# Token tile outermost in the TensorE turns between sub-layers of a six-layer transformer stack

## What was changed

In both functions the token tile is the outer loop: tile 0 of all eight channel blocks into the four banks, then tile 1. The waits for the banks are taken ahead of tile 0's first write to each; a bank is marked as turned after its tile 1 part. The same matmuls and transposes are issued, into the same places.

```diff
         def to_cols(key, rows, first_bank):
-            for b in range(KT // 2):
-                bk = first_bank + b
-                bank_wait(bk)
-                for j in range(2):
-                    k = 2 * b + j
-                    for t in range(TT):
-                        w.wait_ge(*at("diag", key, t))
-                        step = mm(bank(bk)[:, (2 * j + t) * P:(2 * j + t + 1) * P], rows[:, t, k * P:(k + 1) * P], diag[:, t, :], True, True)
-                step.then_inc(*mark("cols_turned", key, b))
-                freed[bk] = ("cols_hi", key, b)
+            for t in range(TT):
+                w.wait_ge(*at("diag", key, t))
+                for k in range(KT):
+                    bk = first_bank + k // 2
+                    if t == 0 and k % 2 == 0:
+                        bank_wait(bk)
+                    step = mm(bank(bk)[:, (2 * (k % 2) + t) * P:(2 * (k % 2) + t + 1) * P], rows[:, t, k * P:(k + 1) * P], diag[:, t, :], True, True)
+                    if t == TT - 1 and k % 2:
+                        step.then_inc(*mark("cols_turned", key, k // 2))
+                        freed[bk] = ("cols_hi", key, k // 2)
 
         def turn_cols(key, x_key, first_bank):
-            for b in range(KT // 2):
-                bk = first_bank + b
-                bank_wait(bk)
-                for j in range(2):
-                    k = 2 * b + j
-                    for t in range(TT):
-                        w.wait_ge(*at("x", x_key, t, k // 4))
-                        step = e.transpose(bank(bk)[:, (2 * j + t) * P:(2 * j + t + 1) * P], x_rows[:, t, k * P:(k + 1) * P], ident[:, :])
-                step.then_inc(*mark("cols_turned", key, b))
-                freed[bk] = ("cols", key, b)
+            for t in range(TT):
+                for k in range(KT):
+                    bk = first_bank + k // 2
+                    w.wait_ge(*at("x", x_key, t, k // 4))
+                    if t == 0 and k % 2 == 0:
+                        bank_wait(bk)
+                    step = e.transpose(bank(bk)[:, (2 * (k % 2) + t) * P:(2 * (k % 2) + t + 1) * P], x_rows[:, t, k * P:(k + 1) * P], ident[:, :])
+                    if t == TT - 1 and k % 2:
+                        step.then_inc(*mark("cols_turned", key, k // 2))
+                        freed[bk] = ("cols", key, k // 2)
```

## The computation

```python
for i in range(DEPTH_2):
    h = rmsnorm(x, g[0])
    ...                      # y = the attention of this layer, of h
    x = x + rmsnorm(y, g[1])
    y = sqrelu_mlp(rmsnorm(x, g[2]), mlp_w1[i], mlp_w2[i])
    x = x + rmsnorm(y, g[3])
    x = x + jax.nn.sigmoid(x @ ple_gate_w[i]) * (p[i] @ ple_w[i])
```

## Baseline

| | before |
|---|---|
| median of 3 runs | 2535.11 us |
| profiled execution | 2534.26 us, span 2532.4 us |
| PE busy | 2318.1 us (92%) |
| PE weight load busy | 1937.0 us (76%) |
| DVE busy | 1354.0 us (53%) |
| ACT busy | 1123.4 us (44%) |
| mean granted TensorE clock | 0.938 of full |
| PE idle until a diagonal (L1730) | 31.0 us, 8 times |
| PE idle until a residual half row (L1717, L2296), line 535 | 30.8 us, 16 times |

### Profiler output for the unedited kernel

How to read it: one execution, slowest core, us unless ns; L and a number is a source line. 1 busy time by engine, 2 the same in 40 slices (tenths; PEclk the granted TensorE clock), 3 DMA queues, 4 the chain that set the end, 5 groups by cost and what they waited for, 6 DMA issues and landing times. The chain is left out here.

```text
span 2532.4 us, 30454 instructions
## 1 busy us (share of the span) xinstructions
PE 2318.1 (92%) x12832; PEld 1937.0 (76%) x12832; DVE 1354.0 (53%) x1779; ACT 1123.4 (44%) x1571; POOL 120.2 (5%) x234
## 2 busy tenths in 40 slices
PE   5669999998878999989999989998998999989998
PEld 1247877776648988779978879887867997868986
DVE  4464354453455555655556756545445555565554
ACT  4245342343554444444535555444334444354442
POOL 1010000000200000010002000001000000000000
PEclk7788999999899999989999999999958999989999
DMA  8743353452214555335556305655502555524562
GB/s 301 166 166 100 123 177 117 150 182 84 97 63 133 184 195 175 131 104 183 184 168 188 117 20 171 191 190 172 167 1 88 183 185 176 184 91 139 187 194 100
DMA packets 222865, 375.13 MB, mean 148 GB/s; under 512 B 6866, under 2 KB 145370, under 8 KB 222602
## 3 DMA queue, kind: packets, MB, share of 16 engines
q1 hardware_dynamic: 216970, 354.56, 43.0%
q0 software_dynamic: 5760, 18.64, 2.8%
HBM read 370.03 MB, written 3.15 MB: 147 GB/s over the span
## 5 line engine op out<-in xcount | busy, mean ns | idle before, releaser
L1696 DVE TENSOR_TENSOR raw_split<-raw,hi 128x2048 fp32r<-128x2048 f32 x337 | 766.7, 2290 | 514.0 <-ACT hi L1182 513.9
L1182 ACT ACTIVATE hi<-raw 128x2048 fp32r<-128x2048 f32 x337 | 638.1, 1910 | 452.3 <-PE psum L459 330.6
L459 PE MATMUL psum<-hcols_split,hi 128*128 128x256 f32 (+1 forms) x4128 | 815.3, 298 | 6.4 <-DVE hcols_split L1746 3.4
L459 PEld LDWEIGHTS psum<-hcols_split,hi 128*128 128x128 f32 x4128 | 664.2, 193 | 33.1 <-issue 8.4
L459 PE MATMUL psum<-hcols_split,raw_split 128*128 128x256 f32 (+1 forms) x2064 | 611.8, 296 | 0.0
L459 PE MATMUL psum<-hi,work_split 128*128 128x512 f32 x1856 | 574.9, 389 | 0.0
L459 PEld LDWEIGHTS psum<-hcols_split,raw_split 128*128 128x128 f32 x2064 | 397.6, 193 | 9.5
L459 PEld LDWEIGHTS psum<-hi,work_split 128*128 128x128 f32 x1856 | 348.5, 188 | 72.1
L459 PE MATMUL psum<-raw_split,work_split 128*128 128x512 f32 x928 | 361.1, 389 | 0.0
L459 PE MATMUL psum<-hi,hcols_split 128*128 128x512 f32 (+1 forms) x1024 | 316.8, 390 | 20.0 <-DVE hcols_split L2074 12.0
L459 PE MATMUL psum<-work 128*128 128x256 f32 (+6 forms) x852 | 206.7, 403 | 43.3 <-DVE hcols_split L1823 17.8
(11 more groups left out here) (292 smaller groups left out, 1564.2 us busy)
## 6 DMA issues: line engine op xcount, KB each, us to landing
raw<-in_mlp_w SPq DMA_DIRECT2D x128, 1024.0 KB, 5.4
raw<-in_w_ada SPq DMA_DIRECT2D x48, 1024.0 KB, 5.5
raw<-in_w_mlp_in SPq DMA_DIRECT2D x32, 1024.0 KB, 5.6
raw<-in_w_mlp_out SPq DMA_DIRECT2D x32, 1024.0 KB, 5.1
raw<-in_da_w_in SPq DMA_DIRECT2D x24, 1024.0 KB, 5.2
raw<-in_ple_gate_w SPq DMA_DIRECT2D x16, 1024.0 KB, 4.8
raw<-in_fox_w_in SPq DMA_DIRECT2D x12, 1024.0 KB, 5.3
raw<-in_nsa_w_in SPq DMA_DIRECT2D x10, 1024.0 KB, 5.2
```

The source lines that it names most:

```text
L459: return e.matmul(out_, lhs, rhs, start=start, stop=stop, skip_group_check=True)
L1182: act(hi[c % HI_SLOTS][:, :], raw[c % RAW_SLOTS][:, :], ACT.Copy).then_inc(*mark("chunk_hi", c))
L1696: e.tensor_tensor(twin(r), r, h.bitcast(F32), subtract).then_inc(*mark("chunk_lo", c))
```

## Expected

It took the time to be set by when each turn's first bank is whole, then by ScalarE's pace. 2535.1 - 2 (transposing turns) + 6 (diagonal turns), a little off for the clock, gave 2539 us, range 2533 to 2544.

## On the chip

The kernel needs nearly the same time, 0.28% more.

The kernel became slower by about a quarter of a per cent: 2541.06 us median (2539.36 to 2546.01, 10 runs) against 2534.97 us (2531.29 to 2537.27, 10 runs); ratio 1.0028, 95% interval [1.0019, 1.0038]. In a later comparison on one chip it took 2542.72 us against 2534.35 us, ratio 1.0029 [1.0018, 1.0040].

A forecast was written before the change was run, and what follows sets the result against it.

The forecast's parts named there:

- its largest term: Five turns by diagonal matrices: the first bank needs ten products after the first diagonal, losing 6 to 7 us in all.
- its two smaller ones: Transposing turns gain some 2 us; a clock that idles less takes a little more off the total.
- The size of that loss: Diagonal turns: about 2 us lost in layer 0's first, some 1.2 us in one, 1 to 1.5 us in three others.
- Nothing catches up: Diagonal turns: ScalarE takes two pairs of up to 1.02 us per bank, longer than TensorE, so the delay stays.
- About nine transposing turns gain 0.2 us each: Transposing turns not behind a gate: first bank needs two transposes after tile 1's half arrives, not three; some 2 us gained.
- A clock that idles less: TensorE's clock over the kernel: idles less after the change, taking a little off the summed time.

## Afterwards

### Why the prediction was right on the time, and where its steps failed

The forecast was 2539 us, somewhat slower, in a range of 2533 to 2544; it came to 2541.1 us. Its largest chance, 0.50, lay on a change within 0.2%, and the change was 0.28%. The sum was near because its largest term was; its two smaller ones were off, and that they came to little is a cancelling that the forecast had not seen.

**The main cause.** The five turns by diagonal matrices make ScalarE's first pass over the columns late by 7.7 us in all (7.70 and 7.75 us in two traces of the whole change). Tile 0's eight products, about 0.4 us each at half clock, are put ahead of tile 1's first two, and the second diagonal is only 0.8 to 1.7 us behind the first; so the first bank needs ten products where it needed four, and all behind it moves with ScalarE. With these five turns put back and the transposes left changed, the kernel took 2534.1 us against 2534.8 us before; with these five alone changed it took 2537.9 us against 2534.8 us, and 2539.74 us against 2534.35 us in a second comparison. With tile 0 ahead by only four channel blocks the five turns lost 0.84 us. That kernel took 2531.1 us, which is less than before, and the turns don't explain why.

**The size of that loss** was forecast as 6 to 7 us: 2 us in the first turn (measured 1.96), 1.2 us in the last (0.70 and 0.75), 1 to 1.5 us in each of the others (1.27 to 2.38). The mechanism was right, and its total somewhat small. The second turn was mis-sized: TensorE was still in earlier products, partly at half clock, when the first diagonal came, and the turn started 2.1 us after it. In the third and fourth turn the size rests on the clock that they met: 1.3 to 1.4 us were lost at a granted clock of 0.60 to 0.62, and 2.0 us at 0.50 with the diagonal turns alone changed.

**"Nothing catches up"** (after the first bank, what is late stays late) held in the traces of the whole change up to the fifth turn: 7.40 and 7.37 us of the loss were left there. It failed in part in the kernel's time. With the diagonal turns alone changed, the turns lost 7.4 to 7.5 us, but the kernel ended 3.1 and 5.4 us late (ratios 1.0015 [1.0006, 1.0024] and 1.0020 [1.0012, 1.0029]). One place where an early loss can be made up is seen in the old order: TensorE's own turn ends after the first bank's columns are ready, and the product waits for that. At the fifth turn of before VectorE's part of the first bank was done at 790.25 (789.56 plus 0.69), and the product started at 791.99, just as the last products with the diagonals ended. From the first diagonal to this product it was 8.10 us (791.99 less 783.89), and with the whole change 7.26 us (800.13 less 792.87), though ScalarE started 0.75 us later. The rows of before:

```profile
789.56 0.69 DVE L1734 TENSOR_TENSOR hcols_split<-work,hcols_split 128x512 fp32r<-128x512 f32 x1 [3.71 <-ACT hcols_split L1238]
...
791.99 0.48 PE L459 MATMUL psum<-hcols_split,hi 128*128 128x256 f32 x2
```

How much of the difference that makes is not shown.

**"About nine transposing turns gain 0.2 us each"** (2 us in all, for a first bank that needs one transpose less) is the step that failed. It priced the first bank alone and took each turn's gain as the same. Between the blocks the turn gained just that (0.19 us), but the turns are of three kinds:

- Ahead of a gate product the gain was up to six times that. Before, 15 transposes lay on TensorE's own path between tile 1 and the product; now eight do. At half clock (0.22 us a transpose) that is 1.1 us, at full clock 0.1 us. Three of four turns took 1.2 to 1.3 us less in the first trace of the whole change, and the fourth took 0.8 us more, with a lower clock behind it (0.61, before 0.75). With these four alone changed the kernel took 2531.5 us against 2534.8 us.
- Ahead of an MLP the turn itself gained 0.1 to 0.5 us, and three of four then lost 1.0 to 1.5 us up to the next residual half row, as the granted clock in the first 5 us of products was 0.71, 0.50 and 0.50, where it had been 1.00, 0.79 and 0.81.
- Behind a gate product nothing changed (0.03 us and less), as forecast: there ScalarE waits for the last half row.

The twelve turns together came to nothing alone (2534.1 against 2534.8 us, ratio 0.9997 [0.9988, 1.0005]).

**"A clock that idles less"**, a small gain in the forecast's sum, did not come: the mean granted clock was the same, 0.937 to 0.938 by the median of the runs, and it fell where it costs most. In the turn ahead of the first of these MLPs the granted clock was indeed higher: 0.94 from 1127.0 to 1132.4 us, where before had 0.72 from 1117 to 1123 us. But it then fell in the products. Before, in the same place, it was 1.00 from 1123 to 1128 us; after it was 0.72 from 1132.4 to 1137.4 us. Windows of before and then of after (length; busy us of PE, PEld, DVE, ACT and POOL; granted clock; DMA share and GB/s):

```profile
1117.00:1123.00 6.00, 3.29 (x18) 3.17 (x17) 3.46 (x7) 2.89 (x8) 1.73 (x4) 0.72 0.82 248
1123.00:1128.00 5.00, 5.00 (x43) 4.99 (x42) 2.01 (x5) 4.89 (x8) 1.29 (x4) 1.00 0.53 174
```

```profile
1127.00:1132.40 5.40, 2.40 (x18) 1.72 (x17) 3.29 (x6) 2.74 (x8) 1.73 (x4) 0.94 0.74 230
1132.40:1137.40 5.00, 5.00 (x32) 5.00 (x33) 2.05 (x6) 4.89 (x8) 1.29 (x4) 0.72 0.68 224
```

A stretch at half clock did no harm in this turn, where ScalarE sets the pace; in the products TensorE does. That the new order of the transposes brings the fall is shown: in three traces with it the granted clock in these 5 us was 0.71 or less behind the turn between the blocks and the first three MLP turns, and with the old order it was 0.78 or more. What moved it was argued, not isolated: TensorE was busy for 3.29 of 6.00 us in the turn and for 2.40 of 5.40 us now, and it stands still for 1.05 us just ahead of the product, where before it did not, because it has finished its transposes. The Trainium skill, TensorE: Matmul & The Clock Gate, section What's actually happening, has the gate follow how busy TensorE has lately been, on a beat of its own that does not start anew with the kernel; the traces agree in that the fall came behind the idle stretch and at places that differ between runs of equal code (behind the first MLP turn 0.71 in one execution of the whole change and 0.50 in the other).

**Still open.** The whole change stood 3 us above the diagonal turns alone in both comparisons, though the transposes alone cost nothing. In both traces of the whole change 2.0 us were lost between the fifth turn and the last residual half rows, where the transposes alone gained 0.7 us; 1.6 us of it lie in the last layer's attention. In its last 65 us TensorE was busy for 51.5 us with the 237 matmuls that took 49.2 us before (granted clock 0.79, before 0.81, and 0.89 with the transposes alone). Where the clock falls differs in those traces, and no run here separates that. Open too is why the kernel with the diagonal turns by four blocks took 3.7 us less than before.

### What to carry to other kernels

Ask which piece the next engine can start on, and count what is put ahead of it: filling a wait of 1 us with work of 3 us delays that piece by about the rest. The right amount is what fits into the wait: eight blocks ahead cost 7.5 us over five turns, four blocks 0.84 us, and in the one turn with a wait of 1.7 us four blocks gained 0.4 us. Where an engine must finish its own queue before it comes to the next product, moving work into its wait pays, as it did ahead of the gate products: 1.1 us in a turn whose transposes ran at half clock, 0.1 us at full clock. The same edit can do both in one kernel, so it is to be judged turn by turn.

### What the runs showed of the hardware

- With code that is the same up to that point, the first diagonal came between 1.18 us earlier and 3.67 us later than in the trace of before, and the fifth turn's columns up to 2.3 us earlier with the early distance taken off (the kernel with the gate turns alone changed). A difference of 2 us in one trace is no finding; the five diagonal turns, each taken from its own first diagonal, agree to 0.05 us between two traces of the same kernel. Between kernels with the same turn code they agree only where the clock does (turn 3: 1.27 us lost at 0.62, 1.98 us at 0.50).
- Shortening TensorE's queue right ahead of a product went with a lower clock where it matters: 23 matmuls in the product's first 5 us (granted 0.50) where 34 (0.79) had gone through.
- In the diagonal turns a 128x128 fp32 product took 0.43 us at a granted clock of 0.50 (22 records in 4.68 us) and 0.23 us at 1.00 (22 in 2.54 us). Fifteen transposes took 3.46 us at 0.50 and 1.85 us at 1.00.
